# ScalarE's order in the heads of two attentions and of an HGRN stage

**Profiler page.** The page is one execution under the profiler, slowest core; times in us unless marked ns, Lnnn a source line. Parts: engine busy times, 40 slices in busy tenths (PEclk is TensorE's granted clock), DMA queues, the critical chain, the costliest instruction groups (busy, mean ns, idle before and its releaser), DMA issues.

```text
span 2804.5 us, 33202 instructions
## 1 busy us (share of the span) xinstructions
PE 2674.6 (95%) x12200; PEld 2118.8 (76%) x12200; DVE 1576.1 (56%) x1809; ACT 795.0 (28%) x1379; POOL 1518.9 (54%) x815
## 2 busy tenths in 40 slices
PE   7999999999989999999998999899999999899999
PEld 6777788888766668888876787688887666588887
DVE  4765576673576657567445577423333887633222
ACT  4444321011235543001122243301112676311101
POOL 4332367676544336667664643566665433366664
PEclk9999999999999999999999999999999999999999
DMA  4211165563222125566322321233332111133332
GB/s 132 60 46 38 61 196 166 179 187 90 83 60 61 53 61 173 179 188 194 97 83 68 90 61 53 69 97 97 97 98 83 53 55 58 53 98 95 99 95 71
DMA packets 423044, 271.91 MB, mean 97 GB/s; under 512 B 9739, under 2 KB 408981, under 8 KB 422933
## 3 DMA queue, kind: packets, MB, share of 16 engines
q1 hardware_dynamic: 407330, 216.81, 26.8%
q10 hardware_dynamic: 15602, 53.54, 5.7%
HBM read 268.22 MB, written 2.10 MB: 96 GB/s over the span
## 4 chain that ended last, share of the span: by engine, by line
PE 83%; DVE 10%; ACT 4%; issue 2%; DVEq 0%; ACTq 0%; POOL 0%; POOLq 0%
PE ps L429 12%; PE ps L430 12%; PE ps L431 12%; PE pair L429 8%; PE pair L430 8%; PE pair L431 8%; PE ps L900 2%; PE ps L901 2%; PE ps L902 2%; PE ps L1846 2%; PE ps L1848 2%; PE ps L1847 2%; PE pair L1482 1%; DVE arena L597 1%; PE pair L1080 1%
## 5 line engine op out<-in xcount | busy, mean ns | idle before, releaser
L391 POOL TENSOR_TENSOR w_lo<-w_raw,w_hi 128x1024 fp32r<-128x1024 f32 x404 | 990.0, 2451 | 1252.7 <-PE ps L431 608.0
L385 POOL TENSOR_SCALAR w_hi<-w_raw 128x1024 fp32r<-128x1024 f32 x404 | 542.3, 1342 | 6.7 <-DMA w_raw<-in_w_in_e_dram 6.7
L429 PE MATMUL ps<-x_hi,w_hi 128*128 128x512 f32 x1040 | 428.9, 412 | 17.4 <-DVE x_lo L828 16.2
L431 PE MATMUL ps<-x_hi,w_lo 128*128 128x512 f32 x1040 | 411.3, 396 | 0.0
L430 PE MATMUL ps<-x_lo,w_hi 128*128 128x512 f32 x1040 | 411.3, 395 | 0.0
L989 ACT ACTIVATE tt<-sq 128x512 f32<-128x512 f32 x128 | 81.0, 633 | 1072.9 <-DVE sq L1027 552.6
L1020 DVE TENSOR_TENSOR m_lo<-tt,m_hi 128x512 fp32r<-128x512 f32 x128 | 257.9, 2021 | 0.0
L429 PEld LDWEIGHTS ps<-x_hi,w_hi 128*128 128x128 f32 x1040 | 199.0, 191 | 70.7 <-issue 28.5
L430 PEld LDWEIGHTS ps<-x_lo,w_hi 128*128 128x128 f32 x1040 | 199.5, 192 | 43.5 <-issue 5.8
L431 PEld LDWEIGHTS ps<-x_hi,w_lo 128*128 128x128 f32 x1040 | 198.9, 191 | 43.2
L429 PE MATMUL pair<-x_hi,w_hi 128*128 128x512 f32 x544 | 212.2, 390 | 0.0
(11 more groups left out here) (397 smaller groups left out, 4434.9 us busy)
## 6 DMA issues: line engine op xcount, KB each, us to landing
w_raw<-in_w_mlp_dram SPq DMA_DIRECT2D x128, 512.0 KB, 4.2
w_raw<-in_mlp_w_dram SPq DMA_DIRECT2D x128, 512.0 KB, 4.0
arena<-in_ada_w_dram ACTq DMA_DIRECT2D x96, 512.0 KB, 4.0
w_raw<-in_w_in_ab_dram SPq DMA_DIRECT2D x28, 512.0 KB, 3.7
w_raw<-in_w_in_e_dram SPq DMA_DIRECT2D x24, 512.0 KB, 3.9
w_raw<-in_w_qkv_o_dram SPq DMA_DIRECT2D x24, 512.0 KB, 3.8
w_raw<-in_w_qkv_dram SPq DMA_DIRECT2D x24, 512.0 KB, 3.7
w_raw<-in_w_ple_gate_dram SPq DMA_DIRECT2D x16, 512.0 KB, 3.8
```

The source lines that it names most:

```text
L385: nc.gpsimd.tensor_scalar(w_hi[:, j, :, :], w_raw[:, j, :, :], 1.0, 1.0, ALU.mult, ALU.mult).then_inc(w_cut_hi, 1)
L391: nc.gpsimd.tensor_tensor(w_lo[:, j, :, :], w_raw[:, j, :, :], w_hi[:, j, :, :].bitcast(F32), ALU.subtract).then_inc(w_ready, 1)
L429: nc.tensor.matmul(bank[:, :], w_hi[:, j, k, :], hi[:, k, :], start=(k == 0), stop=False)
L431: last = nc.tensor.matmul(bank[:, :], w_lo[:, j, k, :], hi[:, k, :], start=False, stop=(k == ND - 1))
```

**Old kernel.**

| what | value |
|---|---|
| median of 3 runs | 2800.37 us (2799.89 to 2802.64) |
| profiled execution, its time / its span | 2806.56 us / 2804.5 us |
| granted TensorE clock, mean | 0.985 |
| TensorE busy | 2674.6 us (95%) |
| VectorE busy | 1576.1 us (56%) |
| GpSimd busy | 1518.9 us (54%) |
| ScalarE busy | 795.0 us (28%) |
| chain that ended last: PE / DVE / ACT | 83% / 10% / 4% |

**Reference program.**

```python
def diff_attention(...):              # 8 heads, two half heads r of 64 each
    logits = einsum(q_blk, k) - slopes * dist      # causal
    probs = softmax(logits, axis=-1)
    attn = probs[:, :, 0] - lam * probs[:, :, 1]
    o = rms_norm(attn @ v, sub_gain) * (1.0 - lam_init)

def stick_breaking_attention(q, k, v):  # 16 heads of 64, two at a time
    z = einsum(qb, kb) * scale
    log_beta = log_sigmoid(z)
    log_one_minus = where(mask, log_beta - z, 0.0)
    later = cumsum(log_one_minus, axis=3, reverse=True) - log_one_minus
    o = where(mask, exp(log_beta + later), 0.0) @ v

def mixer_conv_hgrn(...):             # 4 heads of 128
    f = lower_bound + (1.0 - lower_bound) * sigmoid(hf)
    o = hgrn2_chunkwise(q, 1.0 - f, v, log(f))
    # scores[t,s] = sum_k q[t,k] k[s,k] exp(b[t,k] - b[s,k]), b = cumsum(log f)
    y_b = rms_norm(o, hg_norm) * silu(hg)
```

**Change tried.** In both attentions and the HGRN stage, instructions change places on their engine; none is added or removed. First attention: TensorE turns v at the third item, behind the end of the next query's projection, and no longer at the end of the second item; ScalarE's copy of the output's high part (`o_high`) moves behind the copy of the turned weights. Second attention: ScalarE's copy of the turned weights (`kept`) moves ahead of the logarithm of the item two on (second and fourth item) or ahead of all of that item's functions and of v's copy (third item). HGRN: ScalarE takes the last level's decay ahead of the next head's logarithm, and VectorE joins level 0 ahead of level 1's subtraction and takes the next head's gate product behind the last level's join.

```diff
--- before.py
+++ after.py
@@ -2040,6 +2040,8 @@
             for g in range(N_ITEMS):
                 u, i, b, n = item(g)
                 f.parts(pe, u, i, 0)
+                if i == 2:
+                    f.v_turn(pe, u, at_mix.at(6, "o_ln"))
                 pe.wait_ge(*at_share.at(g, "diff"))
                 for kb in range(b + 1):
                     last = nc.tensor.transpose(pair[g % 3][:, 0, kb * P:(kb + 1) * P],
@@ -2053,8 +2055,6 @@
                 scores(g + 3)
                 if i == 0:
                     f.k_sum(pe, u + 1, ps[1], at_mix.at(u - 1, "o_ln") if u else None)
-                if i == 1:
-                    f.v_turn(pe, u, at_mix.at(6, "o_ln"))
                 if i == 2:
                     f.q_sum(pe, u + 2, ps[1])
             o_sum(7, ps[6])
@@ -2108,8 +2108,6 @@
                 if i == 0 and u:
                     raw(u - 1)
                 if i == 1:
-                    if u:
-                        o_high(u - 1)
                     f.k_root(act, u + 1, ps[1])
                 if i == 2:
                     f.squared(act, "q", u + 2)
@@ -2120,6 +2118,8 @@
                 act.wait_ge(at_turn, g + 1)
                 nc.scalar.activation(at_w[:, 0:b + 1, b * P:(b + 1) * P],
                                      pair[g % 3][:, 0, 0:n].rearrange("p (k t) -> p k t", t=P), ACT.Copy).then_inc(at_kept, 1)
+                if i == 1 and u:
+                    o_high(u - 1)
                 if i == 0:
                     if u:
                         o_root(u - 1, ps[1])
@@ -2295,17 +2295,26 @@
         def stick_scalar(act):
             f = st_front
 
-            def soft(g):
-                if g >= N_ITEMS:
-                    return
+            def soft(g, ahead_of_ln=None):
+                if g < N_ITEMS:
+                    u, i, b, n = rising(g)
+                    buf = st_log[g % 3][:, :, 0:n]
+                    act.wait_ge(st_z, g + 1)
+                    nc.scalar.activation(buf, pair[g % 3][:, :, 0:n], ACT.Abs).then_inc(*st_soft("abs"))
+                    act.wait_ge(*st_soft.at(g, "abs"))
+                    nc.scalar.activation(buf, buf, ACT.Exp, scale=-1.0).then_inc(*st_soft("exp"))
+                if ahead_of_ln is not None:
+                    kept(ahead_of_ln)
+                if g < N_ITEMS:
+                    act.wait_ge(*st_soft.at(g, "exp"))
+                    nc.scalar.activation(buf, buf, ACT.Ln, bias=1.0).then_inc(*st_soft("ln"))
+
+            def kept(g):
                 u, i, b, n = rising(g)
-                buf = st_log[g % 3][:, :, 0:n]
-                act.wait_ge(st_z, g + 1)
-                nc.scalar.activation(buf, pair[g % 3][:, :, 0:n], ACT.Abs).then_inc(*st_soft("abs"))
-                act.wait_ge(*st_soft.at(g, "abs"))
-                nc.scalar.activation(buf, buf, ACT.Exp, scale=-1.0).then_inc(*st_soft("exp"))
-                act.wait_ge(*st_soft.at(g, "exp"))
-                nc.scalar.activation(buf, buf, ACT.Ln, bias=1.0).then_inc(*st_soft("ln"))
+                act.wait_ge(st_turn, g + 1)
+                nc.scalar.activation(st_w[:, :, 0:b + 1, b * P:(b + 1) * P],
+                                     pair[g % 3][:, :, 0:n].rearrange("p r (k t) -> p r k t", t=P), ACT.Copy
+                                     ).then_inc(st_kept, 1)
 
             def mixed(u):
                 act.wait_ge(st_pv, u + 1)
@@ -2331,14 +2340,13 @@
                     f.k_root(act, u + 1, ps[1])
                 if i == 2:
                     f.squared(act, "q", u + 2)
+                    kept(g)
                     f.v_natural(act, u)
                 if i == 3:
                     f.q_root(act, u + 2, ps[1])
-                soft(g + 2)
-                act.wait_ge(st_turn, g + 1)
-                nc.scalar.activation(st_w[:, :, 0:b + 1, b * P:(b + 1) * P],
-                                     pair[g % 3][:, :, 0:n].rearrange("p r (k t) -> p r k t", t=P), ACT.Copy
-                                     ).then_inc(st_kept, 1)
+                soft(g + 2, g if i in (1, 3) else None)
+                if i == 0:
+                    kept(g)
                 if i == 0 and u < 7:
                     f.taken(act, "v", u, st_v)
                 if (u, i) == (6, 1):
@@ -2412,7 +2420,7 @@
         conv_dve = Steps(sem("conv_dve"), ["y0", "y1", "y2", "t", "lo"])
 
         hfront_act = Steps(sem("hfront_act"), ["g", "ln", "abs0", "e0"])
-        hfront_dve = Steps(sem("hfront_dve"), ["f", "k", "b", "d0", "d1", "z0"])
+        hfront_dve = Steps(sem("hfront_dve"), ["f", "k", "b", "d0", "z0", "d1"])
         hgrn_pe = Steps(sem("hgrn_pe"), ["diag", "lv0", "lv1", "v_turn", "lv2", "lv3", "k_turn", "lv4", "lv5", "ds", "lv6", "o"])
         hgrn_act = Steps(sem("hgrn_act"), ["abs1", "e1", "eb", "abs2", "e2", "kd", "abs3", "e3", "vn", "abs4", "e4", "kn",
                                            "abs5", "e5", "abs6", "e6"])
@@ -2627,10 +2635,9 @@
                     gates(u + 1)
                 if u:
                     o_high(u - 1)
+                decay(u, 6)
                 if u < 3:
                     logs(u + 1)
-                decay(u, 6)
-                if u < 3:
                     plain(u + 1, "q", hg_qs[:, (u + 1) % 2, :])
                     decay(u + 1, 0)
                     plain(u + 1, "v", hg_v)
@@ -2743,8 +2750,8 @@
             conv(3)
             summed(0)
             to_boundary(0, 0)
+            joined(0, 0)
             to_boundary(0, 1)
-            joined(0, 0)
 
             for u in range(4):
                 def out_part(n):
@@ -2783,11 +2790,12 @@
                 to_boundary(u, 6)
                 if u < 3:
                     forget(u + 1)
-                    gate(u + 1)
                 take_level(u, 4)
                 out_part(4)
                 out_part(5)
                 joined(u, 6)
+                if u < 3:
+                    gate(u + 1)
                 if u:
                     rest(u - 1)
                 take_level(u, 5)
@@ -2806,8 +2814,8 @@
                 take_level(u, 6)
                 out_part(7)
                 if u < 3:
+                    joined(u + 1, 0)
                     to_boundary(u + 1, 1)
-                    joined(u + 1, 0)
             gated(3)
             rest(3)
```

**After the run.** The edit hardly moved the run time (-0.36%).

The changed kernel takes 2791.8 us (median of 9 executions, 2789.03 to 2794.1) where the kernel before takes 2800.79 us (9 executions, 2796.87 to 2802.64): ratio 0.9964, 95% interval 0.9956 to 0.9973, which is 7.6 to 12.3 us.

What follows compares the result with a forecast made beforehand. The prediction took TensorE to set the time in all three stages, with the second attention's waits in a loop. Terms of 5, 4 and 1 us made about 10 us: 2790.5 us, between 2784 and 2797.5.

Steps and rivals of the forecast that it cites:

- 5 us from the first attention: First attention: of two TensorE waits won, 2.8 us and about 2.5 us, 5 us was expected to stay.
- 4 us from the HGRN stage: HGRN stage: of the 9.8 us that TensorE's level products wait in six places, 4 us was expected to be won.
- 1 us from the second attention: Second attention: TensorE gives most of what it wins back at the product with v; 1 us was expected.
- the wait for the turned weights is won whole: First attention: the copy, run ahead of the output's high part, should be in time, winning TensorE's 2.8 us wait.
- turning v fills most of the wait for the query's copy: First attention: turning v falls into TensorE's 3.4 us wait, filling up to 0.4 us of it; about 2.5 us won.
- the rest returns as a wait of the chain of scan, boundary and level 0: HGRN stage: part of the time won on level products returns as a wait for this chain; 4 us stays.
- gets barely shorter: Second attention: the loop of key's sum, root, longest item's functions, scan, weights and product with v hardly shortens; 1 us won.
- 0.58 us ahead, 0.63 us taken out: Second attention: early copy puts 0.58 us ahead of longest item's logarithm; 0.63 us of another logarithm leaves ahead of last copy.
- The rival that the early copy would wait for TensorE's transposes: Second attention: copy waits ahead of the longest item's logarithm, 1.5 us a head over seven heads, ending at about 2802 us.

**Why the prediction was right in the sum, and where a step was wrong.**

The forecast was 2790.5 us, 10 us faster, as 5 us from the first attention, 4 us from the HGRN stage and 1 us from the second attention. Measured were 2791.8 us, 9.0 us faster by the medians (ratio 0.9964, 0.9956 to 0.9973). **The main cause is that two short waits of TensorE in most heads of the first attention are gone: changed alone, that stage's order took the kernel from 2800.93 to 2796.45 us (ratio 0.9982, 0.9974 to 0.9991), and the stage from 228.7 to 223.8 us at equal clock.** The HGRN stage gave about 3 us more within itself; the second attention gave nothing. That the sum came within 1 us owes something to luck: at equal clock the terms forecast as 5, 4 and 1 us were 4.9, 3.1 and -0.3 us.

- *First attention: TensorE bounds it, the wait for the turned weights is won whole (2.8 us) and turning v fills most of the wait for the query's copy (2.5 us).* Right in mechanism; the two sizes were off. The copy of the turned weights no longer stands behind the output's high part, and turning v stands in the wait for the query's copy. Each move alone won its own part, 3.3 us for the high part and 1.7 us for turning v; the sum of 5 us held because the errors cancel. From head to head the moves won 0.65 and 0.36 us, and 0.99 us together. Turning v is work and has to be done anyway, so it wins no more than its own length: the four transposes take 0.43 us from start to start, the wait took 0.56 us. Why the high part's move won 0.1 us a head more than the wait that the profile shows (0.5 to 0.6 us) is open.
- *HGRN: 4 us, the rest returns as a wait of the chain of scan, boundary and level 0.* Right in the main, somewhat large in size. TensorE's waits there fell from 10.4 to 6.6 us: those at the last level are gone, those at the next head's level 0 fell from 1.5 to 0.5 us in two of the three. What returned stands at another place than the one named, ahead of the output product, which waits for VectorE's masked copy of the last level: 2.0 us instead of 0.6. The stage went from 150.7 to 147.6 us at equal clock. Changed alone, this stage moved the kernel's median by nothing (2801.51 against 2800.93 us), because those executions had a granted clock of 0.985 in the median against 0.987; among executions at 0.987 it was 3.0 us faster. Why the clock was lower is not known. In each of the three profiles with this order, that of the whole change among them, the stage behind it had 17.1 us at 1.2 GHz and took 414.5 us, against 10.2 us and 412.8 to 413.0 us in four of the five others, so about half of the gain was given back there; whether the order causes that is not shown.
- *Second attention: a loop sets its time, it "gets barely shorter", 1 us won.* The loop was right, the step "0.58 us ahead, 0.63 us taken out" (what the early copy adds ahead of the longest item's logarithm, and what leaves the way to the last copy) failed in its sum: ScalarE's part of the loop did get shorter, but VectorE's part was taken as unchanged and grew. By the starts of instructions, the way from the key's sum over ScalarE to VectorE's first instruction on the longest item took 0.35 us more (5.58 to 5.93 us), VectorE's way to the exponential of the weights 0.58 us more (8.08 to 8.66 us), and ScalarE's way from there to the product with v 0.67 us less (5.08 to 4.41 us); the rest, 10.22 us of TensorE, stayed. The sum, +0.26 us, is the change of a head's time, 28.96 to 29.22 us. VectorE's scans began 1.06 us ahead of a subtraction of GpSimd, and the second of them stood still until it ended: 4.54 us where before they took 2.34. Before, the subtraction began 2.03 us after the scans, and it was the two operations behind them that took longer, 3.28 us for 1.67; net of that the scans' 2.20 us are 0.59. Seven of the stage's eight pairs of such scans took 4.5 us after the change, two of eight before. The rival that the early copy would wait for TensorE's transposes, 1.5 us a head, did not come: ScalarE ran it right behind the longest item's exponential, 0.48 us. Changed alone, this stage's order left the kernel at 2802.45 us (ratio 1.0005, 0.9996 to 1.0014). TensorE's waits in the stage, 18.4 us in all, were 18.4 us afterwards, at other instructions.
- That a loop sets this stage's time was shown by putting the second item's copy back behind the logarithm and keeping the rest of the change: TensorE waited for the scores of that item again, 3.3 us, but a head took 28.38 us instead of 29.22, the scans 2.34 us, and the stage 237.2 us instead of 239.9; the kernel took 2789.75 us, 2.0 us below the changed one by the medians, which their intervals do not settle.

VectorE's second scan standing still bears out the Trainium skill, "SBUF — State Buffer", section "Who interferes with whom", where a VectorE instruction with two SBUF inputs and a GpSimd instruction that reads SBUF exclude each other and the one that comes first keeps the other waiting. The trace agrees: the second scan, begun after GpSimd's subtraction, ended 1.08 us after it, about a scan's length (1.2 us), and in the kernel before, where the scans came first, they took 2.34 us.

The stages at equal clock add up to 4.9 + 3.1 - 0.3 = 7.7 us; executions that both had a granted clock of 0.987 took 2801.0 us before (mean of 7, of the 29 taken with the experiments) and 2792.6 us after (mean of 5), 8.4 us less. What lies between these and the 9.0 us of the medians is no more than the times are uncertain. The three orders changed alone do not add up to the whole: -4.5, +0.6 and +1.5 us by the medians, 2.4 us less in sum. The clock is a large part of that gap: with the executions brought to one granted clock by 2.2 us per 0.001, the means differ from before by -4.9, -3.7 and +1.5 us, 7.1 us less in sum, and the whole change's by 8.4 us. By the executions at 0.987 alone the sum is 5.2 us. The 1 to 3 us that are left are not explained.

**What to carry to other kernels.**

Before a wait is counted as time won, ask whether the engine that waits bounds the stage or lies in a loop with others. In the first attention ScalarE had time to spare (it was busy 112.6 of 230.4 us there) and most of the waits was won; in the second a loop through three engines set the head's time, and 7.1 us of waits only moved to two other instructions. In a loop only what shortens the loop counts, and an order that shifts VectorE's work by a microsecond against GpSimd's has to be checked against the rows of GpSimd that it then meets. Here the second attention's order was better with one of its three copies left where it was.

**What the runs showed of the hardware that was not expected.**

The granted clock of one and the same kernel differs from execution to execution: from 0.985 to 0.989 in the 29 of before, which took 2796.50 to 2806.59 us, and 2.2 us go with 0.001 of it. A change of a few microseconds can therefore vanish in the median of a kernel, as the HGRN stage's did; the granted clock of each execution, or a stage's length at equal time at 1.2 GHz, brings it out.
